# Taking four padding tensors out from around the float32r matmul operands in SBUF

**Profile.** How to read it: one execution, slowest core, us unless ns; L and a number is a source line. 1 busy time by engine, 2 the same in 40 slices (tenths; PEclk the granted TensorE clock), 3 DMA queues, 4 the chain that set the end, 5 groups by cost and what they waited for, 6 DMA issues and landing times.

```text
span 2864.7 us, 36987 instructions
## 1 busy us (share of the span) xinstructions
PE 2730.5 (95%) x14045; PEld 2338.0 (82%) x14045; DVE 1891.3 (66%) x3534; ACT 1193.5 (42%) x1927; POOL 537.9 (19%) x393
## 2 busy tenths in 40 slices
PE   8999999989998999999998999999999989999997
PEld 6787878878877999999997888888888547788886
DVE  3334765755555778786985889888887496444434
ACT  5445243233213454547994333333333445322322
POOL 0122220220000678772000112111110011000000
PEclk9999999999999999999999999999999999999999
DMA  4112101003562677775668889988984200232220
GB/s 163 52 52 89 59 30 45 30 30 116 216 226 90 226 288 281 279 248 200 258 243 297 338 328 352 339 329 333 347 320 145 83 30 21 90 103 103 88 103 30
DMA packets 141359, 501.19 MB, mean 175 GB/s; under 512 B 13400, under 2 KB 67072, under 8 KB 111616
## 3 DMA queue, kind: packets, MB, share of 16 engines
q1 hardware_dynamic: 122752, 364.60, 35.7%
q0 software_dynamic: 18432, 134.23, 11.9%
HBM read 450.53 MB, written 48.25 MB: 174 GB/s over the span
## 4 chain that ended last, share of the span: by engine, by line
PE 78%; DVE 11%; ACT 4%; DMA 3%; issue 2%; POOL 1%; SPq 0%; DVEq 0%; POOLq 0%; ACTq 0%
PE bank L247 21%; PE bank L249 21%; PE bank L248 21%; DVE xn L1534 2%; PE bank L2157 2%; DMA w_raw<-in_w_in_dram 2%; PE bank L1119 1%; PE bank L1109 1%; PE bank L1125 1%; PE bank L742 1%; DVE M L2947 1%; DVE whl L243 1%; DVE m L2943 1%; ACT whl L237 1%; PE bank L2745 1%
## 5 line engine op out<-in xcount | busy, mean ns | idle before, releaser
L247 PE MATMUL bank<-HH,uhl 128*128 128x384 f32 x1024 | 345.7, 338 | 1.9 <-POOL uhl L1660 1.9
L249 PE MATMUL bank<-HH,uhl 128*128 128x384 f32 x1024 | 342.8, 335 | 0.0
L248 PE MATMUL bank<-HL,uhl 128*128 128x384 f32 x1024 | 342.6, 335 | 0.0
L247 PE MATMUL bank<-vhl,awhl 128*128 128x512 f32 x768 | 301.1, 392 | 11.8 <-DVE awhl L2374 10.8
L249 PE MATMUL bank<-vhl,awhl 128*128 128x512 f32 x768 | 300.7, 392 | 0.0
L248 PE MATMUL bank<-vhl,awhl 128*128 128x512 f32 x768 | 300.7, 391 | 0.0
L1716 POOL DMA_INDIRECT gs<-in_uv_dram,idx x128 | 154.1, 1204 | 770.5 <-DVE x L1741 477.8
L2314 ACT ACTIVATE vhl<-vraw 128x1024 fp32r<-128x1024 f32 x128 | 135.7, 1061 | 321.8 <-PE bank L249 283.9
L1660 POOL TENSOR_TENSOR uhl<-ur,uhl 128x1024 fp32r<-128x1024 f32 x69 | 168.0, 2446 | 319.8 <-ACT uhl L1654 319.6
L243 DVE TENSOR_TENSOR whl<-w_raw,whl 128x2048 fp32r<-128x2048 f32 x49 | 114.6, 2339 | 160.3 <-ACT whl L237 160.3
L247 PE MATMUL bank<-HH,whl 128*128 128x512 f32 x528 | 213.7, 405 | 4.7 <-DVE whl L243 4.0
(11 more groups left out here) (421 smaller groups left out, 6241.3 us busy)
## 6 DMA issues: line engine op xcount, KB each, us to landing
ur<-in_peer_u_dram SPq DMA_DIRECT2D x128, 512.0 KB, 5.2
vraw<-in_peer_v_dram SPq DMA_DIRECT2D x128, 512.0 KB, 6.2
w_raw<-in_w_in_dram SPq DMA_DIRECT2D x36, 1024.0 KB, 5.0
xn<-in_ada_rows_dram SPq DMA_DIRECT2D x48, 512.0 KB, 4.7
g_scratch<-stg SPq DMA_DIRECT2D x12, 2048.0 KB, 7.9
gti<-g_scratch SPq DMA_DIRECT2D x16, 1536.0 KB, 11.8
wf_raw<-in_f_w_in_dram SPq DMA_DIRECT2D x22, 1024.0 KB, 4.8
act_scratch<-ag SPq DMA_DIRECT2D x96, 192.0 KB, 2.8
```

The costliest lines, as they stand in the source:

```text
L247: e.matmul(out, l[0], r[0], start=start, stop=False)
L248: e.matmul(out, l[0], r[1], start=False, stop=False)
L249: return e.matmul(out, l[1], r[0], start=False, stop=stop)
```

**Starting point.**

| what | value |
|---|---|
| time, median of 3 runs | 2866.46 us (2865.67 to 2866.51) |
| profiled execution, its own time | 2866.46 us |
| its span | 2864.7 us, 36987 instructions |
| TensorE clock granted, mean | 0.983 of full speed |
| TensorE matmul busy | 2730.5 us (95%) |
| TensorE weight load busy | 2338.0 us (82%) |
| VectorE / ScalarE / GpSimd busy | 1891.3 / 1193.5 / 537.9 us |
| chain that ended last, by engine | PE 78%, DVE 11%, ACT 4%, DMA 3%, issue 2%, POOL 1% |
| chain, lines L247, L249, L248 | 21% each |

**Reference program.**

```python
def first_block(x, ...):
    h = rms_norm(x, mix_norm_w[l])
    proj = jnp.einsum('bsd,de->bse', h, w_in[l])
    ...                                              # stick-breaking attention, gated delta rule
    x = x + jnp.einsum('bsd,de->bse', merged, w_out[l])
    h2 = rms_norm(x, ffn_norm_w[l])
    x = x + peer_ffn(h2, peer_w_q[l], peer_keys1[l], peer_keys2[l], peer_u[l], peer_v[l])

def second_block(x, c, ...):
    h = rmsnorm(x, g_mix[i]) * (1 + sc_m) + sh_m
    x = x + gt_m * dsa_mixer(h, ...)
    h = rmsnorm(x, g_ffn[i]) * (1 + sc_f) + sh_f
    x = x + gt_f * conv_ffn(h, ...)
    return rmsnorm(x, g_final)
```

**Change tried.** Four calls that give out a padding tensor are taken out. No instruction of any engine changes.

```diff
     x1 = new.sb("x1", [P, NT, D])
-    new.sb("before_HH", [P, 24])
     HH = new.sb("HH", [P, KT, S], F32R)
     HL = new.sb("HL", [P, KT, S], F32R)
-    new.sb("after_HL", [P, 40])
     vec = new.sb("vec", [P, 280])
...
         W2 = Weights(new, "wq", 3, D).plan(*[("parts", a["peer_w_q"][c], D) for c in range(14)])
-        new.sb("before_wqhl", [P, 32])
         W2.hl = [new.sb(f"wqhl{i}", [P, 2, D], F32R) for i in range(2)]
...
         cv = [new.sb(f"cv{i}", [P, S]) for i in range(2)]
-        new.sb("before_ghl", [P, 32])
         ghl = [new.sb(f"ghl{i}", [P, 2, S], F32R) for i in range(3)]
```

**Outcome.** The edit cost 0.69% of the run time.

The kernel takes 2884.32 us (median of 5 runs, 2881.3 to 2886.13) where it took 2865.67 us (5 runs beside it): 1.0069 times as long, 95% interval 1.0058 to 1.0081. Taking the padding away costs 19 us. The forecast was no change, 2867 us.

The account below looks back on a forecast made before the run. The prediction took TensorE to bound the kernel, busy for 2730.5 of 2864.7 us. Its sum was 2866.5 + 0 = 2866.5 us, given as 2867 us with a range of 2860 to 2884 us.

Parts of the forecast that it names:

- rows taken as evidence about places: Split matmul: 512-column times of 389 to 392 ns at several places modulo 256 were read as hardly any offset cost.
- the term of the change: Split matmul on TensorE: moving the tensors removes nothing from the path and adds nothing, 0 us.
- two writes of ScalarE, called padded and unpadded: ScalarE's writes of padded wqhl, 1051 ns, and unpadded uhl, 1052 ns, cited as showing hardly any offset cost.
- The other side: Matmuls reading HH or HL: operands meeting at one place might cost 5 ns each, adding 34 us; chance one in four.

**Why the prediction was wrong.**

**The main cause, outright.** A float32r matmul of 512 columns follows the one before it after 227 ns when its moving and its stationary operand start at the same place modulo 256 bytes in a partition, and after 232 to 235 ns at nearly every other distance that was tried. The four paddings had put HH, HL, wqhl and ghl at the place of their partners. Without them 3816 matmuls lie apart and cost 6 to 8 ns more each, 26 us by count, with another 1.2 us from 3072 matmuls of 384 columns; the kernel went from 2865.67 to 2884.32 us. Two runs show that the distance and not the place does it: with the partners moved by the same 96 bytes and HH left where the change put it, HH's matmuls were back at 227 to 228 ns and the kernel at 2868.91 us; with vhl and awhl (the experts' second table and their gated activations), a pair that the change left alone, moved 128 bytes apart, 227 became 233 ns and the kernel before lost 14.6 us.

**The step that failed: rows taken as evidence about places, when they all had the same distance.** The prediction argued that tensors at several places modulo 256 share a time of 389 to 392 ns, hence places don't matter, and put the term of the change at 0 us; it measured 27 us by count and 19 us of time. Every pair that it compared had a distance of zero: HH and wfhl both at 224, ghl and wfhl both at 224, vhl and awhl both at 96. The rows could not show the cost of a distance, whatever it was. Its two writes of ScalarE, called padded and unpadded, went to one place as well: wqhl and uhl both lay at 224. The text did say that no matmul could be seen at both places; that should have widened the range.

**The places themselves were wrong.** The prediction counted from zero and put HH at 96 before and at 0 after. In the built program all of the left side lies 128 bytes further on modulo 256, and HH goes from 224 to 128. The right end was not worked out at all; its tensors lie at 224, so the paddings matched the left to the right. The widths in the code give the differences between tensors of one end, not a common place for both ends.

**The other side had the sign right and the mechanism the wrong way round.** The prediction held it possible, at 0.24, that HH and HL would come to lie at the same place as their partners and that this would cost 5 ns on 6,700 matmuls, 34 us. It is the reverse: they lay at their partners' place before, and leaving it costs. That 5 ns is near the measured 6 to 8 ns is luck. It came from the 394 ns of hl with whl, a pair at distance zero in both kernels: in the profiled execution of the kernel before, 10 of its 384 matmuls ran at the lower clock of 1.2 GHz and took 581 ns on average, the other 374 took 390 ns, and after, where none ran at the lower clock, the mean is 390 ns. The price also falls almost alone on the matmuls of 512 columns: the 3072 of 384 columns went from 173.8 to 174.2 ns and the 384 of 256 columns stayed at 120 ns.

**What was right:** no instruction and no transfer changed, the writes of ScalarE kept their times (1051 and 1052 ns for wqhl, 1052 for uhl), though wqhl went from 224 to 96, and TensorE bounds the kernel, so what a matmul loses is mostly time.

**Why 27 us by count are 19 us of time.** The end of the kernel gives all of its part: from the first matmul of HH with wfhl to the last of wfhl with ghl it takes 360.7 us before and 371.7 us after, 11.0 us more, where the count says 8.0 + 3.0 us. Ahead of it 16 us by count became 5 us in the two profiled executions. Part of the rest can be TensorE's clock, which differs from one execution to the next. Busy time by engine, then the granted clock and the DMA, from 480 to 720 us, of before, then after:

```profile
480.00:720.00 240.00, 222.83 (x1398) 194.81 (x1397) 143.23 (x214) 86.96 (x130) 33.74 (x28) 0.96 0.16 58
```

```profile
480.00:720.00 240.00, 223.32 (x1423) 193.40 (x1422) 144.20 (x215) 87.57 (x132) 33.77 (x28) 0.99 0.15 55
```

Here after has a granted clock of 0.99 against 0.96, and its lag behind before, taken on the same matmul of both, falls from 6.7 us at 484 us to 2.8 us at 718 us. Such a difference needs no change of places: the run that moved awhl alone has the code and the places of before up to 1540 us, shows a clock of 0.98 in the same stretch, and is 2.9 us ahead of before at 718 us. Up to the last stage the clock was at its lower level, 1.2 GHz, for 85 us before and 68 us after; at half the rate those 17 us are worth up to 8.5 us, an estimate. The waits of TensorE for VectorE's low parts of whl and awhl also shrank, from 16.0 to 12.2 us. Together that is up to 12 us, enough for the 11 us that are missing between these two executions; that they account for it is not shown, and how the medians divide is not settled.

**The two reads of a matmul.** The Trainium skill, "SBUF — State Buffer", section "Who interferes with whom", gives TensorE two SBUF read ports, one for the moving operand and one for the weights, calls them independent, and says that TensorE never waits on anyone. By that rule the place of one operand would not bear on the other; here it does, by 6 to 8 ns in a step of 227 ns, and the measurement decides. Whether the two reads themselves meet, or something behind them, no run shows. The same skill, "TensorE: Matmul & The Clock Gate", section "Back-to-back issue gap", has about 216 ns for an isolated gap at 512 columns; this float32r stream with a weight load for each matmul shows 227 ns at its best. By what mechanism the distance acts was not found.

**What to carry to other kernels.**

Where a stream of 512-column float32r matmuls bounds the kernel, look at where its two operands start, and give them the same place modulo 256 bytes: here it is worth about 3% of each such matmul, for 96 to 160 bytes of padding. The start of a tensor comes from everything given out ahead of it, so any new small tensor can move a whole set of operands; read the places from the built program, at both ends. And before rows are called evidence that something doesn't matter, ask whether it varies among them at all.

**What was not expected of the hardware.**

The time of a matmul depends on the distance between its operands in SBUF: 227 ns at zero or 256 bytes, 232 to 235 ns at 32, 96, 128, 160, 192 and 224 bytes (moving less stationary, modulo 256), 228.9 ns at 64. It shows at 512 columns and hardly at 384 (0.4 ns at 160 bytes, 1.2 ns at 32); at 256 columns no pair got slower (119.8 ns at zero, 119.9 at 96 bytes, 118.3 at 224). That 256 bytes count as zero is seen on HH and wqhl before: by the sizes in the code they lie an odd multiple of 256 apart, and take 227.5 ns. The duration of the weight load doesn't show the distance: 188 ns for HH with wfhl, before, then after.

```profile
L247 PEld LDWEIGHTS bank<-HH,wfhl 128*128 128x128 f32 x352 | 66.1, 188 | 13.7
```

```profile
L245 PEld LDWEIGHTS bank<-HH,wfhl 128*128 128x128 f32 x352 | 66.3, 188 | 16.1
```
